# A two-layer pooling and retention encoder step: the prompt's residual stream with model columns on partitions

## The diff under test

- The prompt's residual lives in HT, model columns on partitions and 512 tokens in the free direction; the sample's stays tokens on partitions (HS).
- In all stages but k/v, the prompt's matmuls have 128 weight columns stationary and 512 tokens moving. A bank then holds 128 output columns x 512 tokens. The sample tile, and all of k/v, stay as they were.
- The prompt's Ahi and Alo are made from HT directly. The sample's are still turned.
- A prompt row scale now varies along the free direction. VectorE sums squares over blocks, TensorE sums over partitions (matmul with ones), and a diagonal matrix times ones spreads the scales to a row on all partitions; VectorE empties these banks with a multiply by that row. The SiLU and sigmoid of the prompt then run as second passes on ScalarE.
- Prompt pooling: shifted sums on VectorE in place of band matmuls. Queries are rotated on VectorE with column tables instead of being turned; the retention output, made in token order, is turned by TensorE (two units a head).
- The host lays out x, p, the scale vectors, and y_prompt and new_pool_prompt of the outputs. Loops are unrolled with Python constants.

```diff
-        H = sb("H", [P, NT, D])
+        HT = sb("HT", [P, KT, NP])
+        HS = sb("HS", [P, D])
@@ TensorE: one block s of a stage, token tile or column block t
-                    tok = slice(t * P, (t + 1) * P)
-                    nc.tensor.matmul(acc[:, t], Ahi[:, k, tok], Whi[:, p % 2, kk], start=(s == 0), stop=False)
-                    nc.tensor.matmul(acc[:, t], Ahi[:, k, tok], Wlo[:, p % 2, kk], start=False, stop=False)
-                    mm = nc.tensor.matmul(acc[:, t], Alo[:, k, tok], Whi[:, p % 2, kk], start=False,
-                                          stop=(s == KT - 1))
+                    if s == 0 and q:
+                        e, n = EMPTIED[q - 1, t]
+                        pe.wait_ge(acc_out[e], n)
+                    if first_of and t == 0:
+                        pe.wait_ge(a_lo, (first_of[0] * 3 + first_of[1]) * KT + s + 1)
+                    if flipped and t < NPT:
+                        cols = slice(t * P, (t + 1) * P)
+                        mm(acc[:, t], hi[:, cols], Ahi[:, k, 0:NP], first, False)
+                        mm(acc[:, t], lo[:, cols], Ahi[:, k, 0:NP], False, False)
+                        done = mm(acc[:, t], hi[:, cols], Alo[:, k, 0:NP], False, last)
+                    else:
+                        tok = slice(t * P, (t + 1) * P)
+                        mm(acc[:, t], Ahi[:, k, tok], hi, first, False)
+                        mm(acc[:, t], Ahi[:, k, tok], lo, False, False)
+                        done = mm(acc[:, t], Alo[:, k, tok], hi, False, last)
@@ who empties the five banks of a stage: A ScalarE, V VectorE
+EMPTIED_BY = {"uq": "VVAAA", "kv": "AAAAA", "gt": "VVVVA", "out": "VVVVV", "pg": "VVVVA"}
@@ ScalarE: the leading part of a block straight from HT
+                nc.scalar.activation(Ahi[:, k, 0:NP], HT[:, k], ACT.Copy, scale=scale).then_inc(a_hi, 1)
@@ VectorE: the remainder; banks emptied with the row of scales
+                residue(Alo[:, k, 0:NP], HT[:, k], k, col, Ahi[:, k, 0:NP]).then_inc(a_lo, 1)
+            def scaled(q, t, out):
+                ve.wait_ge(acc_ready, q * NPT + t + 1)
+                nc.vector.tensor_tensor(out, acc[:, t], rstd_row[:], ALU.mult).then_inc(acc_out["V"], 1)
@@ VectorE, gate of the second residual
+                    scaled(q, 0, stage[:, 0])
+                    scaled(q, 1, stage[:, 1])
+                    for t in range(2):
+                        gated_tile(t)                      # waits for the sigmoid, multiplies by p @ W_ple
+                        ve.wait_ge(gated, n * NT + t + 1)
+                        scaled(q, t + 2, stage[:, t])
+                    for t in (2, 3, 4):
+                        gated_tile(t)
@@ ScalarE, the same
+                    for t in range(NPT):
+                        ac.wait_ge(acc_out["V"], count(q, t))
+                        nc.scalar.activation(stage[:, t % 2], stage[:, t % 2], ACT.Sigmoid).then_inc(sig_done, 1)
+                    ac.wait_ge(gated, n + 3)
+                    empty(q, NPT, stage[:, 0], ACT.Sigmoid, rstd[:, NPT:NT])
@@ VectorE, pooling of the prompt
+                    def double(j):
+                        d, src, dst = 2 ** j, sums[j], sums[j + 1]
+                        pool(nc.vector.tensor_tensor(dst[:, :, d:NP], src[:, :, d:NP], src[:, :, 0:NP - d], ALU.add))
+                        pool(nc.vector.tensor_copy(dst[:, :, 0:d], src[:, :, 0:d]))
+                        pool.wait()
@@ TensorE, sums of squares and the row of scales
+                for t in range(NPT):
+                    for i, part in enumerate(parts):
+                        last = mm(bank[:, t:t + 1], part[:, t * P:(t + 1) * P], ones[:, 0:1], i == 0, i == len(parts) - 1)
+                mm(bank, ones[:], diag.rearrange("p t n -> p (t n)")).then_inc(side_ready, 1)
@@ TensorE, retention output of a head
+                        for i in range(2):
+                            bank = unit("ot", l, h, i)
+                            for t in range(NPT):
+                                last = nc.tensor.transpose(bank[:, t * P:(t + 1) * P], oT[:, t, i * P:(i + 1) * P], ident[:])
@@ VectorE, the end
+            for k in range(KT):
+                nc.vector.scalar_tensor_tensor(out=HT[:, k], in0=HT[:, k], scalar=par[:, PC_FIN + k:PC_FIN + k + 1],
+                                               in1=side[:, UNIT["row", 2 * DEPTH] % 2], op0=ALU.mult, op1=ALU.mult) \
+                    .then_inc(y_done, 1)
```

More of the change, by code:

```diff
@@ new lines, with order_of, emptied @@
+K_OUT = (0, 1, 2, 3, 4, 5, 8, 9, 10, 11, 12, 13, 6, 7, 14, 15)
+K_PG = (0, 1, 2, 3, 4, 5, 8, 9, 10, 11, 6, 7, 12, 13, 14, 15)
+ORDERS = (K_PG, K_OUT, K_PG)
+def order_of(q):
+    n = q % G_LAYER
+    return K_PG if n == 0 or n >= Q_PG else K_OUT if n >= Q_OUT else K_PLAIN
+EMPTIED_BY = {"uq": "VVAAA", "kv": "AAAAA", "gt": "VVVVA", "out": "VVVVV", "pg": "VVVVA"}
+def emptied():
+    counts, out = {"A": 0, "V": 0}, {}
+    for q in range(DEPTH * G_LAYER):
+        for t, e in enumerate(EMPTIED_BY[KINDS[q % G_LAYER]]):
+            counts[e] += 1
+            out[q, t] = (e, counts[e])
+    return out
@@ L80, with ready, freed, count @@
+EMPTIED = emptied()
+UNIT = side_units()
+def ready(*key):
+    return UNIT[key] + 1
+def freed(*key):
+    return UNIT[key] + 3
+def count(q, t):
+    return EMPTIED[q, t][1]
 TAIL = 16
-REACH = P + TAIL
 C_MASKP, C_MASKS, C_BANDS, C_HISTS = (i * P for i in range(4))
-C_BAND0, C_BAND = 4 * P, 4 * P + REACH
-C_D = 4 * P + 2 * REACH
+C_INV = 4 * P
+C_D = C_INV + TAIL
 C_D2 = C_D + NT
@@ L88 @@
 C_KS = C_GS + 1
-C_HEAD = C_KS + 4
+C_HEAD = C_KS + 1
+PC = (0, KT, 2 * KT)
+PC_LAYER = 3 * KT
+PC_FIN = DEPTH * PC_LAYER
 STREAMS = (0, 4, 2, 6, 1, 5, 3, 7)
 BLOCK = 2 * SL
-SPREAD_W = 768
 STACK = 3 * SL
 STACK_BASE = 64
[L102 to L126, removed]
+X_GROUPS = ((0, 2), (2, 4), (4, 8), (8, 12), (12, 16))
+H_NEW = 2 * (G_OUT - 1) + NT
+UPOOL = 16 * (SB + 1)
 def build(nc, a):
@@ L271, in load_head @@
[L271 to L296, removed]
@@ new lines, in load_pair @@
+                    sp.dma_start(dst, src).then_inc(w_landed[p % 2], 16)
+            load_pair(0)
+            load_x(sp, 1)
+            for m in range(1, DEPTH * G_LAYER * PAIRS):
+                sp.wait_ge(w_lo, m + 1)
+                load_pair(m)
+            for k in range(0, KT, 2):
+                sp.wait_ge(y_done, k + 2)
+                sp.dma_start(a["y_prompt_t"][:, k:k + 2], HT[:, k:k + 2]).then_inc(y_out, 16)
+            ys = a["y_sample"].rearrange("b s n -> (b s) n")
+            sp.wait_ge(ys_first, 1)
@@ new lines, in t_hi @@
+            def t_hi(l, part, j):
+                ac.wait_ge(side_ready, ready("s", l, part, j))
+                bank = side[:, UNIT["s", l, part, j] % 2]
+                for i, k in enumerate(ORDERS[part][4 * j:4 * j + 4]):
+                    col = l * PC_LAYER + PC[part] + k
+                    last = nc.scalar.activation(Ahi[:, k, NP:TOK], bank[:, i * P:(i + 1) * P], ACT.Copy,
+                                                scale=par[:, col:col + 1])
+                last.then_inc(t_high, 1)
@@ L484, in squares, with square @@
[L484 to L491 removed]
+            def square(nn, k):
+                j = nn * KT + k
+                if k >= 2:
+                    ac.wait_ge(sq_added, j - 1)
+                nc.scalar.activation(stage[:, k % 2], HT[:, k], ACT.Square).then_inc(sq_done, 1)
@@ new lines, in square_sample, with squares @@
+            def square_sample(nn, g):
+                ac.wait_ge(sq_added, nn * KT + 4 * g + 3)
+                nc.scalar.activation(stage[:, 0], HS[:, g * NW:(g + 1) * NW], ACT.Square, accum_out=ssq[:, g:g + 1]) \
+                    .then_inc(ssq_done, 1)
+            def squares(nn, g, s, first):
+                if s == first and g:
+                    ac.wait_ge(ssq_done, nn * G_OUT + g)
+                if first <= s < first + 4:
+                    square(nn, 4 * g + s - first)
+                if s == first + 4:
+                    square_sample(nn, g)
@@ new lines, in _, with heads_uq @@
+            conv_hi(0, 0)
+            hi(0)
+            conv_hi(0, 1)
+            conv_hi(0, 2)
+            for l in range(DEPTH):
+                def heads_uq(h):
+                    q = l * G_LAYER + 3 * h
+                    if h:
+                        ac.wait_ge(side_free, freed("ot", l, h - 1, 1))
+                    elif l:
+                        ac.wait_ge(h_new, H_NEW * l)
+                    else:
+                        ac.wait_ge(a_lo, KT)
+                    for t in (2, 3):
+                        empty(q, t, Z[:, t])
+                    empty(q, NPT, Z[:, NPT], scale=rstd[:, NPT:NT])
@@ new lines, in kv_and_gates, with first_jobs @@
+                    empty(q + 1, NPT, stage[:, 0], ACT.Silu, rstd[:, NPT:NT])
+                def first_jobs(s):
+                    if l == 0:
+                        if s + 3 < KT:
+                            conv_hi(0, s + 3)
+                        if s == 8:
```

(200 more changed lines are left out.)

1334 lines of the change are left out of this document (640 added, 694 removed).

## The program it belongs to

```python
def layer(h, p_i, hist, S0, offset, ...):
    hn = rmsnorm(h, g_mix)
    u, gp, q, k, v, gr = jnp.split(hn @ w_in, 6, axis=-1)          # 6 x 1024 columns
    y_pool, new_hist = pool_mix(u, hist, offset, w_pool, pool_scale)  # trailing mean (2/4/8/16) minus token, 256x256 map
    y_pool = y_pool * silu(gp)
    o, S_new = retention(rotary(q), rotary(k) * RET_DK ** -0.5, v, S0)  # 4 heads of 256, decay, chunkwise
    o = groupnorm(o) * g_gn * silu(gr)
    h = h + concat(y_pool, o) @ w_out
    gate = sigmoid(rmsnorm(h, g_ple) @ w_pg)
    h = h + gate * (p_i @ w_ple)
# after two layers: rmsnorm(h, g_final); outputs are y, the last 15 pooling rows and the retention states
```

## Where the time went without the edit

| | |
|---|---|
| time, median of 3 runs | 2539.55 us (2539.36 to 2540.63) |
| the profiled execution's own time | 2541.57 us |
| its span | 2539.7 us |
| granted TensorE clock | 0.996 |
| TensorE busy, matmuls | 2506.5 us (99%), x11761 |
| TensorE weight loads | 2065.4 us (81%) |
| VectorE busy | 924.1 us (36%) |
| ScalarE busy | 677.3 us (27%) |
| GpSimd busy | 218.1 us (9%) |
| chain that ended last: three weight matmul lines | 29% + 29% + 29% |
| chain: side matmuls (L1164), turns of H (L1160) | 8%, 2% |
| waits of TensorE for VectorE, all | 5.2 us; at the start for a DMA 8.3 us |
| TensorE busy between 2521.0 and 2539.7 us | 0.00 us |
| DMA | 264.72 MB, mean 104 GB/s |

### One profiled run, no edit

How to read it: one execution, slowest core, us unless ns; L and a number is a source line. 1 busy time by engine, 2 the same in 40 slices (tenths; PEclk the granted TensorE clock), 3 DMA queues, 4 the chain that set the end, 5 groups by cost and what they waited for, 6 DMA issues and landing times.

```text
span 2539.7 us, 28273 instructions
## 1 busy us (share of the span) xinstructions
PE 2506.5 (99%) x11761; PEld 2065.4 (81%) x11761; DVE 924.1 (36%) x1483; ACT 677.3 (27%) x1058; POOL 218.1 (9%) x301
## 2 busy tenths in 40 slices
PE   8999999999999999999999999999999999999996
PEld 6888888888887888888888788788788788888885
DVE  3333333333335223433433433433433452234334
ACT  4221122121123122522452122122122132135224
POOL 1101001001001000000010110110110100000003
PEclk9999999999999999999999999999999999999998
DMA  7343243243243323222332432432432433422223
GB/s 252 98 117 124 69 123 118 69 125 117 69 125 106 100 96 104 65 85 75 129 108 77 121 122 71 119 126 71 120 124 67 124 102 96 132 67 84 91 69 114
DMA packets 177665, 264.72 MB, mean 104 GB/s; under 512 B 15769, under 2 KB 122033, under 8 KB 177537
## 3 DMA queue, kind: packets, MB, share of 16 engines
q1 hardware_dynamic: 143968, 174.89, 21.7%
q0 software_dynamic: 23280, 75.31, 8.9%
q10 hardware_dynamic: 10288, 12.70, 2.1%
HBM read 220.84 MB, written 42.00 MB: 103 GB/s over the span
## 4 chain that ended last, share of the span: by engine, by line
PE 98%; DVE 1%; ACT 0%; DMA 0%; ACTq 0%; issue 0%; POOL 0%; POOLq 0%; DVEq 0%
PE acc L1128 29%; PE acc L1130 29%; PE acc L1129 29%; PE side L1164 8%; PE side L1160 2%; PE side L1218 1%; PE osb L1278 1%; PE side L1197 1%; DMA stage<-in_g_ple 0%; PE osb L1164 0%; ACT H L706 0%; DVE Ss L883 0%; ACT stage L508 0%; DVE Alo L744 0%; PE side L1364 0%
## 5 line engine op out<-in xcount | busy, mean ns | idle before, releaser
L1128 PE MATMUL acc<-Whi,Ahi 128*128 128x512 f32 x3200 | 1275.4, 399 | 0.4 <-issue 0.3
L1130 PE MATMUL acc<-Whi,Alo 128*128 128x512 f32 x3200 | 1249.5, 390 | 0.0
L1129 PE MATMUL acc<-Wlo,Ahi 128*128 128x512 f32 x3200 | 1248.4, 390 | 0.0
L453 ACT ACTIVATE Whi<-raw 128x1024 fp32r<-128x1024 f32 x321 | 340.0, 1059 | 1458.2 <-PE acc L1130 1458.2
L1128 PEld LDWEIGHTS acc<-Whi,Ahi 128*128 128x128 f32 x3200 | 602.6, 188 | 130.9 <-issue 3.9
L1130 PEld LDWEIGHTS acc<-Whi,Alo 128*128 128x128 f32 x3200 | 601.8, 188 | 127.9
L1129 PEld LDWEIGHTS acc<-Wlo,Ahi 128*128 128x128 f32 x3200 | 602.9, 188 | 118.3
L734 DVE TENSOR_TENSOR Wlo<-raw,Whi 128x1024 fp32r<-128x1024 f32 x321 | 395.6, 1232 | 711.2 <-ACT Whi L453 708.8
L744 DVE SCALAR_TENSOR_TENSOR Alo<-side,parl,Ahi 128x512 fp32r<-128x512 f32 (+1 forms) x198 | 98.3, 543 | 142.9 <-ACT Ahi L461 113.4
L359 POOL DMA_DIRECT2D out_new_ret_sample<-Ss x64 | 47.1, 737 | 787.9 <-DVE Ss L883 785.5
L1015 DVE COPY Z<-side 128x512 f32<-128x512 f32 (+1 forms) x48 | 28.9, 602 | 229.7 <-PE side L1164 229.7
(11 more groups left out here) (110 smaller groups left out, 1108.7 us busy)
## 6 DMA issues: line engine op xcount, KB each, us to landing
raw<-in_w_in SPq DMA_DIRECT2D x386, 256.0 KB, 3.0
raw<-in_w_out SPq DMA_DIRECT2D x128, 256.0 KB, 3.1
raw<-in_w_pg SPq DMA_DIRECT2D x128, 256.0 KB, 3.0
Ss<-in_state_ret POOLq DMA_DIRECT2D x64, 256.0 KB, 5.6
out_new_ret_sample<-Ss POOLq DMA_DIRECT2D x64, 256.0 KB, 3.1
h_residual<-H POOLq DMA_DIRECT2D x8, 1280.0 KB, 13.6
Z<-h_residual POOLq DMA_DIRECT2D x8, 1280.0 KB, 7.8
X<-kv_parts ACTq DMA_DIRECT2D x16, 384.0 KB, 5.4
```

Source lines behind the costliest of these rows:

```text
L453: nc.scalar.activation(Whi[:, p % 2], raw[:, p % 2], ACT.Copy).then_inc(w_hi, 1)
L1128: nc.tensor.matmul(acc[:, t], Ahi[:, k, tok], Whi[:, p % 2, kk], start=(s == 0), stop=False)
L1129: nc.tensor.matmul(acc[:, t], Ahi[:, k, tok], Wlo[:, p % 2, kk], start=False, stop=False)
L1130: mm = nc.tensor.matmul(acc[:, t], Alo[:, k, tok], Whi[:, p % 2, kk], start=False, stop=(s == KT - 1))
```

## Expected

The prediction took TensorE to bound the kernel, busy 2506.5 of 2539.7 us. Its terms: 2539.6 - 54 (side work) - 5 (waits) - 4 (start) + 5 (end) + 5 (handovers) = about 2487 us, range 2473 to 2503.

## Timing with the edit

New time over old: 0.9884, so faster.

The changed kernel takes 2510.67 us (median of 4 runs, 2510.54 to 2511.2) against 2540.09 us: the ratio is 0.9884, 95% interval 0.9867 to 0.9901. It is faster by 29 us (1.2%), where 53 us (2.1%) were forecast.

The account below looks back on a forecast made before the run.

Parts of the forecast that it names:

- the price of the side work: Between TensorE's weight matmuls: removed turns and band matmuls, less added turns, ones-matmuls and sums, net about 54 us gained.
- 0.109 us a turn: On TensorE: eight turns cost 0.87 us; 384 prompt turns make 42 us, 45 us with last layer's needless ones and p's.
- 0.96 us for each half of a head's band: Prompt's band matmuls on TensorE: 0.96 us per half, twice per head, 15 us removed over eight heads.
- what the new turns and ones-matmuls add: On TensorE: turning the retention's output costs 7 us, equal to the query turns saved; ones-matmuls and sums 6 us together.
- 5 us of old waits: TensorE's waits behind the removed turns: 5 us gained besides the net 54 us.
- 5 us back for the handovers: Stage handovers, VectorE emptying prompt accumulators: about 0.5 us of TensorE wait per gate stage, perhaps 5 us in all.
- the 18 us of waits: TensorE in the old kernel: 18 us of waits in all, beside 2506.5 us busy of 2539.7.
- The loss that the forecast feared most: Rival: accumulators held over 1.5 us at each of 40 handovers, first-stage conversions starving TensorE, about 2555 us; slower given 0.04.
- the 16 closing passes of about 0.7 us: After the last matmul: VectorE passes follow each other where ScalarE's overlapped the stores, about 5 us more.
- direct conversions: At the start: first weight matmul, at 13.51 us behind parameters and turns, starts about 4 us sooner.

## Afterwards

### Why the forecast had the right direction and too large a size

**The main cause of the gain.** TensorE is busy for 98% of either span, and side work between its weight matmuls stands in line with them. The new layout drops 384 turns of the prompt's blocks and others, and the prompt's band matmuls. Between the first and the last weight matmul, the start-to-start time of side instructions went from 289.0 us to 238.2, that of weight matmuls from 2217.5 to 2221.2, together 47.1 us. With 384 turns, whose result nobody reads, put back into the changed kernel it took 2554.5 us instead of 2510.7, 0.114 us each, and was slower than the old kernel's 2540. So the gain is the removed side work, most of it these turns. That the band matmuls gave their part rests on the trace alone: the 128 of them took 13.9 us, start to start, and no run put them back. It isn't the swap of roles: swapping which operand is stationary left the distance of 0.227 us as it was.

**Right: the price of the side work.** The forecast took 54 us net off TensorE's line, from 0.109 us a turn, 0.96 us for each half of a head's band, and what the new turns and ones-matmuls add. Without the two 3.0 us waits, which the trace counts behind side turns, the side time fell by 50.8 + 6.1 = 56.9 us, of which 3.8 us were waits of the old kernel: 53 us of work.

**Wrong: waits.** The forecast took 5 us of old waits away and gave 5 us back for the handovers, from the sigmoid standing between two VectorE passes. The old waits went (5.2 us, of which 3.9 lay between the first and the last weight matmul; the 18 us of waits that the forecast counted in all are 13.8 in the trace, 8.3 of them at the start). The sigmoid handovers cost only 0.2 us each, 1.3 us in sum. But six handovers behind the stages of a head's two gates cost 3.1 us, and the two entries to W_out 6.1 us: VectorE, which has just normalised the last head and is converting activations for W_out, reaches the first prompt bank at 771.7 us and TensorE, done at 769.5, stands still until 772.5. So the handovers cost 10.5 us, not 5, and the largest ones, at W_out, were not in the sum. Moving one turn with its conversions a block earlier (2509.1 us, waits of 2.1 + 0.8 us for 3.0) left the start of the emptying where it was, at 771.8 us: not the place of that turn but VectorE's load holds it. The whole middle gained 47.1 us against 54. The loss that the forecast feared most, over 1.5 us at each of 40 handovers, did not come: 14 of them show a wait, and only the two at W_out more than 0.65 us.

**Wrong: the end, the largest miss.** The forecast priced only the 16 closing passes of about 0.7 us, against passes that had overlapped the stores, and said 5 us more. The trace shows 15.4 us more. The passes do take 10.6 us. What was missing from the sum is the chain in front of them that a scale varying along the free direction needs: squares of whole blocks, sums over partitions, and the row of scales. The forecast had 6 us for the sums and rows of all five norms together, between the weight matmuls; those of the last norm took 8.7 and 2.1 us, with nothing to overlap them. There the sums were 20 float32 matmuls with one moving column, 0.43 us each. With the last four blocks of squares first added on VectorE, so that 4 of these matmuls were left instead of 20, the kernel took 2506.7 us, 4.0 us less. Half of the 20 sums' price was clock: TensorE's granted clock fell from 2.4 to 1.2 GHz 3.3 us after the last weight matmul, while it waited for the last gates and squares. With TensorE kept turning a constant through that gap the same 20 matmuls took 4.5 us and the row 0.9 us instead of 2.1, and the kernel took 2504.6 us. Without those turns it waits 4.7 us ahead of the sums; after such a wait, price what follows at half clock.

**Wrong: the start.** The forecast had direct conversions start the weight matmuls 4 us sooner, since parameters and turns no longer stand ahead of them. They start 0.9 us later (14.4 us). The chain there is a DMA: the sample's 128 KB of x landed after 9.3 us, while GpSimd's loads of the later blocks, tables and sample rows shared the DMA engines with it. The old kernel's start had a load in front too, 8.3 us until TensorE's first instruction, and the forecast read only the parameters and turns behind it. With GpSimd's loads held back until the first blocks were there, the piece landed after 6.3 us and the first weight matmul started at 11.4 us. That is 2.1 us sooner than in the old kernel, still not 4. The Trainium skill, "DMA: Bandwidth & Descriptors", section "Issuing engines are not separate DMA queues", says that transfers issued from different engines share 16 DMA engines and interleave; this case agrees, by the 3.0 us that the later issue gave back.

**What the misses add to.** By the terms as forecast and as measured: end 10.4 us, middle 6.9, start 4.9, together 22 of the 24 us between 2487 and 2510.7; the profiled execution of the old kernel was itself 1.5 us above its median. With the three edits at start and end together the kernel took 2502.3 us. The range (2473 to 2503) had been built around a sum with two chains, at the start and the end, that were never followed piece by piece: its upper end was too low.

### What to carry to other kernels

Where TensorE is in line for 98% of the span, count the side instructions that leave the line, at their start-to-start distance: here that part of the forecast held (53 us against 54). Then write out the chains at both ends in the new layout, operation by operation, since a new norm or transposed scale adds serial steps exactly where nothing overlaps them: here 15 us at the end and 1 us at the start took back a third of a 47 us gain. At each handover of a bank, ask what else the engine that empties it has queued ahead, not only how long the emptying takes.

### What the runs showed of the hardware

- A float32 matmul with a single moving column is not cheap: 0.22 us at full clock (two recorded instructions, 0.112 us apart), 0.43 us at half. The moving column can't be the price, as a turn with 128 of them stands 0.109 us from the next. Each of its two instructions has a 128x128 weight load (187 ns at full clock, 333 at half, overlapping the one before), and in the sums at the end the loads fill 8.61 of 8.66 us. That the loads set the price is inferred from this; no run changed them alone.
- Both kernels show two stretches of 3.4 us at half clock behind short idle times of TensorE at the entry to W_out. The window of the kernel after (busy us and count of PE, PEld, DVE, ACT, POOL, then granted clock, DMA share, GB/s):

```profile
773.80:777.20 3.40, 3.40 (x10) 2.63 (x9) 3.07 (x5) 2.58 (x4) 0.00 (x0) 0.50 0.05 23
```

  TensorE started 10 matmuls in it; in the execution whose later loads were held back, the same place ran at 1.00 with 17. There the idle time of 3.0 us was the same, so it doesn't by itself decide, and the W_out stages were 2.6 us shorter for both stretches, 1.3 us each. Executions of the edited kernels differ by this much among themselves, which limits what a difference of 2 us between two of them can show.
- The first weight matmuls ran at half clock in both kernels: 0.43 us apart from 13.5 to 18.5 us before and from 14.4 to 19.3 us after, about 0.23 us apart behind that.
- Turns kept the clock at full speed, and brought it back. With 68 turns, then 4 sums, then 24 turns behind the last weight matmul the clock stayed at 1.00 for 16.4 us:

```profile
2468.60:2485.00 16.40, 12.56 (x104) 11.19 (x102) 12.74 (x24) 5.80 (x9) 1.20 (x1) 1.00 0.07 29
```

  With 44 turns and then 20 one-column sums it fell at the end of the sums, and rose again 3.4 us later, with only turns in between. The Trainium skill, "TensorE: Matmul & The Clock Gate", section "Part 4: PE-mode transpose", says that the full clock does not engage for the transpose mode, which does not count as busy in the same way. For these float32 turns the two runs show full clock held and regained, and the measurement decides.
- A float32 VectorE pass over 512 elements with two tensor operands took 0.69 us, from PSUM or SBUF alike. The Trainium skill, "VectorE: DVE Perf Modes", section "The TRN2 errata", gives (N + 151)/0.96 ns for a float32 add of two tensors, 691 ns at N = 512. The trace agrees (686 ns for the adds of L1198, 671 to 693 ns for the multiplies of L839 and L1134).
